# The opening of a hybrid decoder step on eight cores: own columns first, half of the query chunks later, key banks one by one

## The chip, the cores and the metric

One Trainium2 chip, one program on all 8 cores. Each core owns 128 of the 1024 prompt rows and one of the 8 sample sequences (8 rows). The metric is the device time of the slowest core, in microseconds. Three runs of the kernel before gave 514.47, 515.63 and 517.15, so a median of 515.63.

## The reference

One layer: RMSNorm, one input projection whose 3072 columns are q, k, v of a stick-breaking head group (SB, 8 heads of 64) and q, k, v of a dilated-window group (DIL, 8 heads), attention for the prompt and against caches for the sample, per-group norm, output projection, MLP with squared ReLU, norms.

```python
proj = _rmsnorm(x, g) @ w                    # x: (rows, 1024), w: (1024, 3072)
# SB:  a = exp(log_sigmoid(z) + exclusive reversed cumsum of log_sigmoid(-z)), strictly causal
# DIL: three dilations (128,1) (512,4) (2048,16), softmax each, mixed by their denominators,
#      with a T5 bias table: 32 buckets x 8 heads, looked up by distance
mixed = concat(rmsnorm(o_a), rmsnorm(o_b)) @ w_out
x = x + mixed;  x = x + square(relu(rmsnorm(x) @ w_up)) @ w_down
```

The mixture of dilations is computed as one softmax whose logits get the logarithm of how many dilations reach a distance (the "log counts").

## The kernel before

Everything is laid out with features on the partitions. The prompt's keys and values are needed for all rows up to the core's own, so each core projects k and v for T = 1032 columns, in three banks of BANK = 344 columns; the last 136 columns (OWN0 on) are the core's own 128 rows and its 8 sample rows. Queries are needed for these 136 alone.

The projection runs in chunks of 128 output columns. The `Plan` (L66) writes out one order of steps, and each of the five engines walks the same list and issues its own part of each step, so within an engine the order is fixed. Chunks 0 to 7 are the queries (4 SB, then 4 DIL), chunks 8 to 23 keys and values. A query chunk is one item of 8 fp32 products (two instructions each, L585). A key or value chunk is three items, one per bank, each of 24 products of 344 columns (L594): weights and x are both split into a high and a low part and three of the four cross terms are summed. ScalarE makes the high part of the weights (`split`, L894), GpSimd the low part (L491), or VectorE for the first key chunk (L1088). Two PSUM slots take the items in turn, so item i waits for the eviction of item i-2 by VectorE (`evict`, L1164 to L1184), which also multiplies by the inverse root.

The x columns come as twelve groups of two feature blocks and one bank (`load_x`, L406), in a ring of four buffers: ScalarE makes the high part (L901) and squares them (L909), VectorE the low part (L1154), GpSimd adds the squares up (L513, L515), TensorE sums them over the partitions (L840), ScalarE takes the root of each bank (L916), VectorE inverts it (L1093). The own columns are loaded first (L422) and squared by GpSimd (L530), summed at L847 and gained at L1140. All of these loads are issued by SyncE in program order: own columns, then query weights (`load_query`, a ring of four) alternating with x groups, then small tables whose elements lie scattered (L411 to L416), key weights.

After the chunks begin the keys, the list carries numbered places ("halves": two per item of a key or value chunk), at which attention steps are put: `sk`/`dk` are sample scores against gathered keys (L687), `kturn` their transposition (L1232), `pick` the bias table by a one-hot product (L829) which VectorE adds to the log counts (L1114), `score` the prompt scores (L612), `turn` and `value` the rest of a pair of heads (L631, L644). In a DIL pair a product of one row of ones with a row of large negatives marks the columns ahead of the prompt's start (L617); `dilated` on VectorE (L1200) then takes the scores and the bias, which lies in `at_stay`, loaded at L354. GpSimd issues the gathers of cache rows (L505) from a ring of three buffers.

The dense stage follows when all items are done: 36 weight pieces of 1 MB, with TensorE busy throughout.

Of the kernel before, what the change touches and what calls it, by code (L numbers as in the profile page):

```python
# [6 lines left out]
F32 = mybir.dt.float32  # L7
# [9 lines left out]
P = 128  # L17
# [21 lines left out]
QUARTERS = 4  # L39

# [8 lines left out]
DU = 5  # L49
# [14 lines left out]
PROMPT_AT = [(9, 20, 18), (17, 32, 30), (28, 44, 42), (40, 50, 48), (54, 68, 66), (64, 80, 78), (75, 92, 90), (86, 95, 94)]  # L64


class Plan:


    def __init__(self):  # L70
        q = [("q", k, j) for k in (SB, DIL) for j in range(PAIRS)]
# [3 lines left out]
        self.first_item = {}  # L75
        n = 0
        for c, (what, k, j) in enumerate(self.chunks):
            self.first_item[c] = n
            n += 1 if what == "q" else 3
        self.items = n  # L80
        self.chunk_of = {x: c for c, x in enumerate(self.chunks)}

# [5 lines left out]
        for j in range(PAIRS):  # L88
            for pp, k in ((j, SB), (PAIRS + j, DIL)):
# [15 lines left out]
                for part in range(1 if final else 2):  # L105
                    put(value, "value", pp, part)
        for n in range(16 + DU):
            put(3 + 2 * n, *(("sk", n) if n < 16 else ("dk", n - 16)))

            if n + 2 < 16 + DU:  # L110
                put(4 + 2 * n, "kturn", n + 2)
        put(2, "kturn", 1)
        for turn in range(2):
            put(5 + 2 * turn, "pick", turn)
# [30 lines left out]
        for c in range(len(self.chunks)):  # L145
            self.steps.append(("chunk", c))
            for b in range(1 if self.chunks[c][0] == "q" else 3):
                i = self.first_item[c] + b
                for half in range(2):
                    self.steps.append(("half", c, b, half))  # L150
                    if half:
                        self.steps.append(("item", c, b))
                    if i >= 2 * PAIRS:
                        self.steps += after[2 * (i - 2 * PAIRS) + half]
        for m in range(2 * (self.items - 2 * PAIRS), 120):
            self.steps += after[m]
# [5 lines left out]
    def last_item(self, what, k, j):  # L162
        c = self.chunk_of[what, k, j]
        return self.first_item[c] + (0 if what == "q" else 2)


def attention_stage(nc, cx, a, t, first, u, d, ps, plan):
# [23 lines left out]
    bias_loaded = sem("bias_loaded")  # L191
# [4 lines left out]
    misc = [s for s in steps if s[0] in ("vturn", "sv") or s in (("so_new", SB), ("natural", SB), ("squares", SB))]  # L196
# [1620 lines left out]
```

## Time and profile before

| | us |
|---|---|
| median of three runs | 515.63 |
| the profiled execution: its own time | 518.64 |
| its span on the slowest core (core 7) | 517.1 |
| spans of the eight cores, fastest and slowest | 502.0 to 517.1 |
| TensorE busy of the span | 462.2 |
| VectorE, ScalarE, GpSimd busy | 204.8, 132.8, 89.4 |

The page gives busy time by engine, forty slices of the span with the granted clock of TensorE and the DMA rate, the chain that ended last, and the costliest groups of instructions. Times here are from the start of the span. The span is what lies between the first and the last instruction of a core; the run's own time is 1.5 us more.

### The profile page before, as it was taken

Reading aid. Unit: us, or ns where it says so; the run is one execution under the profiler, and the core shown is the slowest. Engines: PE = TensorE matmul, PEld = TensorE weight load, DVE = VectorE, ACT = ScalarE, POOL = GpSimd, SP = SyncE. Lnnn points to the kernel's source line nnn. Section 1 sums busy time; section 2 is a strip of 40 time slices with the busy share of each in tenths; the row PEclk is TensorE's granted clock in tenths of the full one; section 3 lists DMA queues with packets and bytes.
Section 4 is the critical chain, followed back from the end, with each engine's and each line's share of the span. In section 5 each row is a group of like instructions: output and inputs, shape, how many; then the busy total and the mean of one; then the engine's idle time right before and its main releaser. Section 6 shows DMA issues by size and latency. Waiting matters only on the chain. (4 is left out here: it accounts for less than half of the span.)

```text
span 517.1 us, 11243 instructions; the slowest of 8 cores (502.0 to 517.1 us)
## 1 busy us (share of the span) xinstructions
PE 462.2 (89%) x4210; PEld 419.4 (81%) x4210; DVE 204.8 (40%) x388; ACT 132.8 (26%) x268; POOL 89.4 (17%) x76
## 2 busy tenths in 40 slices
PE   0559488979999999999999999998699999999995
PEld 0549467867988988888889788796699999999995
DVE  1468379585848827224042332621212222200002
ACT  1255240516344242304142032242131000000001
POOL 1154452322212320142233111000000000000000
PEclk9978878999999999999999999999789999999999
DMA  6583955535373563353977456032999999997001
GB/s 154 123 287 118 222 167 182 164 84 194 82 247 117 176 204 50 121 169 95 276 172 229 120 164 156 1 89 77 319 337 340 335 341 342 362 298 273 2 1 43
DMA packets 29564, 93.46 MB, mean 181 GB/s; under 512 B 7065, under 2 KB 14361, under 8 KB 24602
## 3 DMA queue, kind: packets, MB, share of 16 engines
q1 hardware_dynamic: 23882, 74.92, 46.5%
q0 software_dynamic: 4656, 17.30, 11.5%
q10 hardware_dynamic: 976, 0.53, 0.5%
q8 instruction: 36, 0.59, 0.5%
q14 instruction: 14, 0.11, 0.1%
HBM read 90.94 MB, written 10.16 MB: 196 GB/s over the span
## 5 line engine op out<-in xcount | busy, mean ns | idle before, releaser
L594 PE MATMUL both_acc<-pr_x_parts,pr_w_hi 128*128 128x344 f32 x768 | 191.6, 334 | 8.2 <-DVE at_KT L1184 8.2
L594 PEld LDWEIGHTS both_acc<-pr_x_parts,pr_w_hi 128*128 128x128 f32 x768 | 131.7, 192 | 18.0 <-issue 15.9
L594 PE MATMUL both_acc<-pr_x_parts,pr_w_lo 128*128 128x344 f32 x384 | 123.4, 324 | 0.0
L594 PEld LDWEIGHTS both_acc<-pr_x_parts,pr_w_lo 128*128 128x128 f32 x384 | 73.3, 191 | 0.2
L491 POOL TENSOR_TENSOR pr_w_lo<-pr_w_raw,pr_w_hi 128x1024 fp32r<-128x1024 f32 x15 | 37.0, 2464 | 91.1 <-ACT pr_w_hi L894 91.0
L941 ACT ACTIVATE at_wT<-at_turned 128x512 f32<-128x512 f32 x32 | 19.1, 598 | 74.2 <-PE at_turned L631 74.2
L1184 DVE TENSOR_TENSOR at_VT<-both_acc,pr_root 128x344 f32<-128x344 f32 x24 | 12.2, 509 | 48.4 <-PE both_acc L594 43.9
L585 PE MATMUL both_acc<-at_kT,qu_w_query 128*128 128x136 f32 x128 | 19.7, 324 | 11.9 <-DMA qu_w_query<-in_w_in 7.8
L1564 ACT ACTIVATE de_square<-de_x 128x136 f32<-128x136 f32 x8 | 2.1, 308 | 108.9 <-DVE de_x L1576 108.9
L1538 PE MATMUL de_third<-de_h,de_w 128*128 128x136 f32 x256 | 30.0, 279 | 0.0
L1538 PEld LDWEIGHTS de_third<-de_h,de_w 128*128 128x128 f32 x256 | 29.8, 190 | 0.0
L585 PEld LDWEIGHTS both_acc<-at_kT,qu_w_query 128*128 128x128 f32 x128 | 19.4, 233 | 12.4 <-issue 12.2
L1232 DVE STREAM_TRANSPOSE at_kT<-at_ring 128x1024 f32<-128x1024 f32 x21 | 25.9, 1233 | 3.6 <-DMA at_ring<-in_cache_sb_k,pr_k_rows 3.4
L505 POOL DMA_INDIRECT at_ring<-in_cache_sb_v,pr_v_rows x16 | 15.6, 972 | 54.2 <-PE at_sample L748 47.7
L1538 PE MATMUL both_scores<-de_x_gained,de_w 128*128 128x136 f32 x192 | 23.4, 279 | 0.0
L894 ACT ACTIVATE pr_w_hi<-pr_w_raw 128x1024 fp32r<-128x1024 f32 x16 | 17.0, 1063 | 24.0 <-PE both_acc L594 21.5
L505 POOL DMA_INDIRECT at_ring<-in_cache_sb_k,pr_k_rows x16 | 15.6, 976 | 43.3 <-DVE at_kT L1232 38.4
L1538 PEld LDWEIGHTS both_scores<-de_x_gained,de_w 128*128 128x128 f32 x192 | 22.8, 190 | 0.0
L1189 DVE TENSOR_TENSOR_SCAN at_stay<-at_stay 128x1024 f32<-128x1024 f32 x8 | 18.3, 2285 | 9.9 <-ACT at_stay L927 9.9
L631 PE MATMUL at_turned<-keep_consts,at_take 128*128 128x128 f32 x128 | 19.2, 273 | 1.3 <-DVE at_take L1192 1.3
L1154 DVE SCALAR_TENSOR_TENSOR pr_x_parts<-fi_x,keep_gains,pr_x_parts 128x344 fp32r<-128x344 f32 (+1 forms) x24 | 13.4, 605 | 17.1 <-ACT pr_x_parts L901 16.8
L926 ACT ACTIVATE at_take<-both_scores,pr_zb 128x512 f32<-128x512 f32 x16 | 11.0, 688 | 35.2 <-PE both_scores L612 30.5
(197 smaller groups left out, 628.7 us busy)
## 6 DMA issues: line engine op xcount, KB each, us to landing
de_w<-in_w_rest SPq DMA_DIRECT2D x36, 1024.0 KB, 13.6
pr_w_raw<-in_w_in SPq DMA_DIRECT2D x16, 512.0 KB, 5.0
qu_w_query<-in_w_in SPq DMA_DIRECT2D x8, 512.0 KB, 11.6
at_stay<-by_distance SPq DMA_DIRECT2D x8, 512.0 KB, 7.2
out<-in_win_k SPq DMA_DIRECT2D x8, 510.0 KB, 6.5
out<-in_win_v SPq DMA_DIRECT2D x8, 510.0 KB, 5.1
fi_x<-in_xT SPq DMA_DIRECT2D x8, 344.0 KB, 10.1
at_ring<-in_win_k SPq DMA_DIRECT2D x4, 512.0 KB, 4.2
```

What stands on the lines that cost most here:

```text
L491: pool.tensor_tensor(out=t["w_lo"][:, c % 2, :], in0=t["w_raw"][:, c % 2, :], in1=t["w_hi"][:, c % 2, :].bitcast(F32), op=ALU.subtract).th ...
L505: pool.indirect_dma_start(u["ring"][:, r % 3, :], None, src, bass.IndirectOffsetOnAxis(ap=rows, axis=0))\
L585: last = pe.matmul(acc[:, i % 2, 0:OT], w_query[:, c % NQ, kc * P:(kc + 1) * P], x_gained[:, kc, :], start=(kc == 0), stop=(kc == KC - 1))
L594: last = pe.matmul(acc[:, i % 2, 0:BANK], w[:, kc, :], x[:, kc, cols], start=(kc == 0 and part == 0), stop=(kc == KC - 1 and part == 2))
L631: last = pe.transpose(t_ps[:, b * P:(b + 1) * P], u["take"][:, h, x:x + P], t["ident"])
L894: act.activation(t["w_hi"][:, c % 2, :], t["w_raw"][:, c % 2, :], ACT.Copy).then_inc(hi_done, 1)
L941: act.activation(u["wT"][:, h, g * 4:(g + 1) * 4, :], t_ps[:, :].rearrange("p (c q) -> p c q", q=P), ACT.Copy)\
L1154: dve.scalar_tensor_tensor(out=x_lo[:, c, cols], in0=x_in[:, g % NX, i, 0:group_width(g)], scalar=t["gain"][:, c:c + 1], in1=x_hi[:, c, co ...
L1184: dve.tensor_tensor(dst, acc[:, i % 2, 0:BANK], root[:, cols], ALU.mult).then_inc(acc_out, 1)
L1189: dve.tensor_tensor_scan(back, back, back, 1.0, ALU.mult, ALU.bypass).then_inc(scanned, 1)
L1232: dve.transpose(u["kT"][:, n % 2, :, :].rearrange("p x (j k) -> p j x k", k=32), u["ring"][:, n % 3, :].rearrange("p (j x d) -> p j x d", ...
L1538: last = pe.matmul(out, w[:, c, k, :], x[:, k0 + k, :], start=(first and k == 0), stop=(last_part and k == KC - 1))
```

## The change

The order of chunks becomes: 4 SB queries, the first two key chunks, the first value chunk, then the DIL queries one at a time between the other SB key and value chunks. The first two key chunks run bank by bank together, in the order bank 2, bank 0, bank 1 (`FIRST_BANKS`). Own columns, the edge (bank 2 without the own columns) and the groups are stored in DRAM in the order in which they are loaded, so each partition reads one contiguous run. The own columns are squared by ScalarE, the edge's squares go straight to TensorE. The DIL query weights use the ring of the key weights. The padding of the DIL scores is added by GpSimd onto the bias instead of by products on TensorE. The log counts are three more rows of the one-hot table, so that the sum comes out of the product, and ScalarE copies it. The queries of the sample are spread into `pr_qd` through a product with the identity. Attention steps of the first halves move.

```diff
-PROMPT_AT = [(9, 20, 18), (17, 32, 30), (28, 44, 42), (40, 50, 48), (54, 68, 66), ...
+PROMPT_AT = [(12, 22, 20), (20, 33, 31), (30, 44, 42), (40, 50, 48), (56, 68, 66), ...
-        self.chunks = q + kv
+        self.chunks = [("q", SB, j) for j in range(PAIRS)] + kv[:3]
+        for j in range(PAIRS):
+            self.chunks += [("q", DIL, j), kv[3 + j]]
+        self.chunks += kv[3 + PAIRS:]
+        two = (PAIRS, PAIRS + 1)
+        self.items = [(c, 0) for c in range(PAIRS)] + [(c, b) for b in FIRST_BANKS for c in two]
...
-            put(3 + 2 * n, *(("sk", n) if n < 16 else ("dk", n - 16)))
+            m = 8 + (37 * n) // (15 + DU)
+            put(m, *(("sk", n) if n < 16 else ("dk", n - 16)))
...
+            sp.dma_start(x_own[:, :, :], a["x_last"]).then_inc(own_loaded, 16)
             load_query(0)
+            load_edge(0)
+            load_query(1)
+            load_edge(1)
+            load_weights(KEYS_AT)
+            load_query(2)
+            load_query(3)
+            load_small()
+            for g in range(GROUPS, 2 * GROUPS):
                 load_x(g)
+            load_weights(KEYS_AT + 1)
+            load_offsets()
             load_table()
+            for g in range(2 * GROUPS, 3 * GROUPS):
+                load_x(g)
...
+                if s[0] == "item" and s[1] > KEYS_AT and chunks[s[1]][0] == "q":
+                    sp.wait_ge(acc_done, plan.last_number[s[1]] + 1)
+                    load_weights(s[1] + 2)
...
+            def pad_bias(pp):
+                jj = pp - PAIRS
+                pool.wait_ge(pad_in, 16)
+                pool.wait_ge(bias_loaded, 32 * (jj + 1))
+                for h in range(2):
+                    x = u["stay"][:, h, 0:SEQ - OWN]
+                    last = pool.tensor_tensor(x, x, t["pad"][:, :], ALU.add)
+                last.then_inc(bias_padded, 1)
...
+                if s[0] == "turn" and s[1] >= PAIRS - 1 and s[2:] == (1, 1) and s[1] + 1 < 2 * PAIRS:
+                    pad_bias(s[1] + 1)
...
-                if k == DIL:
-                    for h in range(2):
-                        last = pe.matmul(s_ps[:, h, :], t["ones_b"][:, :], t["padb"][:, cols], start=False, stop=True)
...
+            def spread(k):
+                m_ps = free_bank(("spread", k))
+                if k == SB:
+                    pe.wait_ge(small_in, 32)
+                    pe.wait_ge(rooted, 2)
+                pe.wait_ge(acc_out, plan.last_item("q", k, PAIRS - 1) + 1)
+                for b4 in range(4):
+                    x = slice(b4 * 32, (b4 + 1) * 32)
+                    for qa in range(QUARTERS):
+                        last = pe.matmul(m_ps[qa * 32:(qa + 1) * 32, x], t["ident"][:, x],
+                                         u["qs"][:, k * PAIRS:(k + 1) * PAIRS, :].rearrange("p j t -> p (j t)"), start=True,
+                                         stop=True)
...
+            def add_edge_squares():
+                for c in range(KC):
+                    pe.wait_ge(squared, c // 2 + 1)
+                    last = pe.matmul(sums[0], t["ones"][:, :], square[:, c // 2, c % 2, 0:group_width(0)], start=(c == 0),
+                                     stop=(c == KC - 1))
+                last.then_inc(summed, 1)
...
             for s in steps:
+                for g in group_at.get(s, []):
+                    x_high_parts(g)
+                    if g % GROUPS == 1 and g > GROUPS:
+                        bank_root(g // GROUPS - 1)
                 if s == ("chunk", KEYS_AT - 1):
                     split(KEYS_AT)
+                    split(KEYS_AT + 1)
...
+                if s[0] == "pick":
+                    pick_up(s[1])
```

## Rows read from the trace of the kernel before

**Rows 1.** The page: span and line of busy times.
```profile
span 517.1 us, 11243 instructions; the slowest of 8 cores (502.0 to 517.1 us)
PE 462.2 (89%) x4210; PEld 419.4 (81%) x4210; DVE 204.8 (40%) x388; ACT 132.8 (26%) x268; POOL 89.4 (17%) x76
```

**Rows 2.** Waits of TensorE, 0 to 90 us: total, times, longest.
```profile
PE at_misc L847 <- POOL fi_square L530: 11.8, 1, 11.8
PE both_acc L594 <- DVE at_KT L1184: 8.2, 1, 8.2
PE both_acc L585 <- DMA qu_w_query<-in_w_in: 7.8, 1, 7.8
PE both_acc L585 <- DVE at_qs L1165: 4.1, 1, 4.1
PE at_misc L829 <- DVE fi_distances L1114: 1.7, 1, 1.7
PE both_scores L840 <- POOL fi_square L515: 0.8, 1, 0.8
```

**Rows 3.** Waits of TensorE, 85 to 420 us: the longest.
```profile
PE both_acc L816 <- DMA de_w<-in_w_rest: 2.7, 1, 2.7
```

**Rows 4.** Timeline of TensorE: start, duration, work, count, idle before.
```profile
11.77 3.96 PE L847 MATMUL at_misc<-fi_square,keep_ones 128*128 128x136 f32 x16 [11.77 <-POOL fi_square L530]
...
28.18 5.40 PE L585 MATMUL both_acc<-at_kT,qu_w_query 128*128 128x136 f32 x32 [7.81 <-DMA qu_w_query<-in_w_in]
...
43.69 3.87 PE L585 MATMUL both_acc<-at_kT,qu_w_query 128*128 128x136 f32 x32
...
47.72 2.95 PE L594 MATMUL both_acc<-pr_x_parts,pr_w_hi 128*128 128x344 f32 x16
...
74.24 0.63 PE L829 MATMUL at_misc<-fi_one_hot,fi_bias_parts 32*8 32x512 f32 x2
...
97.10 0.65 PE L687 MATMUL at_sample<-at_kT,pr_qd 128*32 128x64 f32 x32
97.69 0.58 PE L594 MATMUL both_acc<-pr_x_parts,pr_w_hi 128*128 128x344 f32 x2
```

**Rows 5.** Windows of 10 us: busy by engine, granted clock, DMA share, GB/s.
```profile
60.00:70.00 10.00, 2.96 (x10) 3.00 (x11) 4.63 (x6) 2.73 (x5) 1.70 (x2) 0.59 1.02 205
...
80.00:90.00 10.00, 8.29 (x67) 6.52 (x65) 9.56 (x15) 0.00 (x0) 1.72 (x2) 0.83 0.39 137
```

**Rows 6.** Groups of instructions by shape, 0 to 98 us: busy, mean ns, idle.
```profile
L901 ACT ACTIVATE pr_x_parts<-fi_x,keep_gains 128x344 fp32r<-128x344 f32 x16 | 8.4, 573 | 13.4 <-DMA fi_x<-in_xT 13.2
...
L909 ACT ACTIVATE fi_square<-fi_x 128x688 f32<-128x688 f32 x8 | 6.1, 763 | 4.7 <-PE both_scores L840 4.7
L491 POOL TENSOR_TENSOR pr_w_lo<-pr_w_raw,pr_w_hi 128x1024 fp32r<-128x1024 f32 x2 | 4.8, 2414 | 1.5 <-ACT pr_w_hi L894 1.5
L1093 DVE RECIPROCAL pr_root<-pr_root 128x344 f32<-128x344 f32 x2 | 4.6, 2300 | 0.0
...
L894 ACT ACTIVATE pr_w_hi<-pr_w_raw 128x1024 fp32r<-128x1024 f32 x3 | 3.2, 1059 | 2.5 <-DMA pr_w_raw<-in_w_in 2.5
```

**Rows 7.** Windows of the DMA engines: length, granted clock, busy share, GB/s.
```profile
2.00:6.00 4.00, 1.00 0.83 162
26.00:30.00 4.00, 0.50 1.00 345
```

**Rows 8.** DMA issues, 0 to 100 us: count, size, median us to landing.
```profile
keep_gains<-in_gains ACTq DMA_DIRECT2D x1, 16.0 KB, 1.9
```

**Rows 9.** Groups of TensorE by shape, whole span: busy, mean ns, idle.
```profile
L612 PE MATMUL both_scores<-at_KT,at_q 64*128 64x512 f32 x64 | 18.1, 641 | 0.0
...
L617 PE MATMUL both_scores<-pr_padb,pr_ones_b 1*128 1x512 bf16 x16 | 4.8, 379 | 0.0
```

**Rows 10.** Timeline of SyncE's issues: the second DIL pair's bias.
```profile
245.88 1.17 SPq L354 DMA_DIRECT2D at_stay<-by_distance  x2
```

**Rows 11.** Timeline of VectorE: first use of that bias.
```profile
258.62 1.22 DVE L1200 SCALAR_TENSOR_TENSOR at_take<-both_scores,at_stay 128x1024 f32<-128x1024 f32 x1 [4.04 <-DMA at_stay<-by_distance]
```

More of the change, by code:

```diff
@@ L39 @@
 QUARTERS = 4
+FIRST_BANKS = (2, 0, 1)
 DIST0 = WIN + TS - 1
@@ L144, in __init__ @@
         self.steps = []
[L145 to L155, printed above, removed]
+        started, m = set(), 0
+        for c, b in self.items:
+            q = self.chunks[c][0] == "q"
+            if c not in started:
+                for x in two if c == PAIRS else (c,):
+                    self.steps.append(("chunk", x))
+                    started.add(x)
+            for half in range(2):
+                self.steps.append(("half", c, b, half))
+                if half:
+                    self.steps.append(("item", c, b))
+                if not q:
+                    self.steps += after[m]
+                    m += 1
+        assert m == 96
+        for m in range(96, 120):
             self.steps += after[m]
@@ L597, in half_item @@
                     last.then_inc(acc_done, 1)
+            def spread(k):
[10 more added lines that the diff above has]
+                                         stop=True)
+                last.then_inc(small["spread", k][1], 1)
             def score(pp, p):
@@ new lines, in x_high_parts, with bank_root, pick_up @@
+                act.activation(square[:, g % NX, :, 0:w], x, ACT.Square).then_inc(squared, 1)
+            def bank_root(n):
+                act.wait_ge(summed, 2 * n + 1)
+                start, end = root_parts[n + 1]
+                act.activation(root[:, start:end], sums[n], ACT.Sqrt, bias=t["eps"][:, 0:1], scale=1.0 / D_MODEL)\
+                    .then_inc(rooted, 1)
+            def pick_up(turn):
+                for i, x, n in picks(turn):
+                    act.wait_ge(picked, i + 1)
+                    rows = slice(i % 4 * 32, i % 4 * 32 + HEADS)
+                    act.activation(fd[rows, i // 4, :], pick_banks[i % len(pick_banks)][0:HEADS, 0:n], ACT.Copy).then_inc(pick_out, 1)
@@ new lines, in decoder_step @@
+                    "x_edge": ([P, KC, OWN0 - 2 * BANK],)})
+                with ExitStack() as own:
+                    first.update(allot(own, "sbuf", "fi", {"own_square": ([P, KC, OT],)}))
+                first.update(allot(early, "sbuf", "fi", {
+                    "one_hot": ([35, TAB], F32R), "x_gained": ([P, KC, OT],), "distances": ([P, 2, 512],),
+                    "rel_bias": ([32, HEADS],), "bias_parts": ([35, 2, HEADS], F32R), "pages": ([P, PAGES], I32),
+                    "tried": ([P, 1],)}))
```

385 lines of the change are left out of this document (198 added, 187 removed).

## The prediction

> **What bounds the kernel now.** I read the page first: TensorE is busy 462.2 of 517.1 us, no other engine above 205 [rows 1]. So the time is TensorE's work plus its idle stretches. Next its waits: six of them before 90 us sum to 11.8 + 8.2 + 7.8 + 4.1 + 1.7 + 0.8 = 34.4 us [rows 2]; in all that follows up to the dense stage the longest is 2.7 us [rows 3]. The change lies where the idle lies. Then the timeline of the opening and the granted clock. Two query chunks are 32 instructions, 3.87 us at full clock and 5.40 us after the 7.8 us gap [rows 4], where the clock was 0.50 [rows 7], the lower of its two levels (1.2 GHz of 2.4). So a gap costs itself and some slow work behind it: the windows from 60 and from 80 us, with the 8.2 and the 1.7 us gap, show a mean of 0.59 and 0.83 [rows 5].
>
> The reference point is 97.69 us, when the third key or value chunk starts [rows 4]. I build the same point for the new kernel and settle what work stands on either side.
>
> **Prices.** Query chunk: 3.87 / 2 = 1.94 us. Own squares: 16 instructions of the same shape, 3.96 us before since they waited for GpSimd's squares, 1.94 when they don't. Item of 24 products: 16 take 2.95 [rows 4], of which some 0.4 is the last one's drain, so 0.16 each and 3.8 us per item. A sample score 0.65, a picked piece of 512 about 0.5 [rows 4]. A pair of prompt scores 18.1 / 16 = 1.13 [rows 9]. A full x group on ScalarE: 2 x 0.57 + 0.76 minus overlaps = 1.82; splitting a chunk's weights 1.06 on ScalarE and then 2.41 on GpSimd; inverting a bank's root 2.30 on VectorE [rows 6], about 1.45 for the 208 columns of the edge in proportion.
>
> **Transfers.** No row shows the opening's loads as they will be. At 2 to 6 us, with rows of 544 B for the own columns, the core moved 162 GB/s with its DMA engines 0.83 busy (195 if full); at 26 to 30 us 345 GB/s at 1.00, mostly 4 KB rows [rows 7]. The new loads read 2.7 to 4.3 KB per partition and stand with the weights' rows, so I take 300 GB/s and keep 200 and 345 as ends. The page "DMA: Bandwidth & Descriptors" of the Trainium skill (Specifications) puts the smallest transfer for full rate at 512 B; by that the old 544 B rows lose nothing and packing them buys nothing. The first stretch does not agree: 195 GB/s at full share against 345. By that rule the own columns would come at 10.9 us again and the gain below would be about 5 us smaller.
>
> With 1.1 us to the first issue and 2 us for the least load to land (1.9 for 16 KB [rows 8]), a load whose bytes add up to B MB lands at 3.1 + B / 0.3: own columns (0.56) 5.0, first query (1.08) 6.7, third (3.50) 14.8, fourth (4.03) 16.5, second key chunk (6.19, behind four x groups) 23.7.
>
> **The new opening, step by step.**
> - First query starts at 6.7, ends 8.7; own squares (ScalarE has them at 6.3) to 10.7; second query 12.7; the third waits for its weights to 14.8, the fourth ends at 18.7. Idle 6.7 + 2.1.
> - Key chunk 0, bank 2: 18.7 to 22.5. ScalarE's split of the edge (four small groups, 1.35 each, from 12) ends at 17.4, before it. Edge squares, 16 instructions of 208 columns, 1.94: 24.5.
> - Key chunk 1, bank 2, waits for its weights: landed 23.7, high part 24.8, low part 27.2. Idle 2.7, end 31.0; the queries' spread, like one sample score, 31.7.
> - Bank 0 needs ScalarE's four groups, which stand behind that split: 24.8 + 4 x 1.82 + a root 0.5 = 32.6, low part of the last 33.2. Only then does VectorE reach the eviction of the first item: invert 1.45, evict 0.65: 35.3, and the bank-0 item, two items later, waits for it. Idle 3.6. It ends at 39.1, with two sums of squares 39.7, and chunk 1 at 43.5.
> - Bank 1: ScalarE's root of bank 0 waits for those sums (39.7); two groups remain, 43.9. VectorE ends its low parts, inverts (2.3) and evicts at 46.6; TensorE waits for that. Idle 3.1. Item to 50.4, then sums, two sample scores, five pieces of the table: 54.9; item 58.7; third sample score and three pieces: 61.2.
>
> Idle is 18.2 against 34.4. A check by work: before, 97.7 - 34.4 = 63.3, of which I estimate 10.2 as slow clock and own squares waiting (2.0 on the squares, 1.5 on the row at 28.18, and that some five times over in the slow windows [rows 4, 5]); less four queries (7.8), scores and sample scores that now come later (2.5 + 1.3), two sums (0.6), plus edge squares and spread (2.6) is 43.5; above I have 43.0.
>
> **From there on.** Lead at the reference point: 97.7 - 61.2 = 36.5. Work still owed: four DIL queries 7.8, first pair's scores 2.5, two sample scores 1.3, second spread 0.65: -12.3. Off TensorE for good: 16 padding products, 4.8 [rows 9]. Together 29.0. Three things are taken back.
> - Clock: gaps of 2 to 4 us remain, and even the 1.7 us gap lies in a slow window [rows 2, 5]. Between none and four slow stretches at 1.5 each (5.40 against 3.87 [rows 4]): I take 3 us off.
> - Padding on GpSimd: two adds of 896 columns, by the 2.41 us for 1024 [rows 6] 4.2 us per DIL pair. For the second pair the bias was issued at 245.9 and VectorE used it at 258.6 after waiting 4.0 for it [rows 10, 11]; now it waits 4.2 more, about as much as TensorE has until its next scores. Other pairs have it loaded early. Queued behind the add on GpSimd are gathers of values. 0 to 6 us; I take 2.
> - Weights of the last SB value chunk are issued only when the DIL query before is done, and ScalarE waits for them one item later. 0 to 3; I take 1.
> The log counts cost TensorE nothing (one-hot rows 32 to 35 lengthen no product) and free VectorE of eight adds; eight copies go to ScalarE, which idles 74% of the span. The spread through TensorE saves VectorE copies that TensorE did not wait for. Extra loads (a 0.46 MB padding tile, four stores of the table for one) fall where TensorE waits for no load [rows 3]. All this at 0, bounds -1 to +2.
>
> 29.0 - 6 = 23.0 us. The profiled execution had a span of 517.1 and a time of 518.6, so 494.1 and 495.6 for the like of it; that execution lay 3.0 above the median 515.6, so the median becomes 492.6. I say 492.
>
> **Rivals.**
> - A, transfers stay slow. Speaks for it: eight cores load at once, and the opening moved 162 GB/s. Against: 345 at 26 us, also on eight cores. At 200 GB/s the second key chunk's weights land at 34.0 instead of 23.7, and all behind them shifts by 10.3: 503. The rule of the page on 512 B, which leaves the own columns at 10.9, gives 497 by itself and belongs here.
> - B, everything meshes: 345 GB/s (2.6 us earlier), no slow stretch (3), nothing given back (3): 484. For it: TensorE never waits long in the middle. Against: the two eviction waits stand in VectorE's own order and no transfer shortens them.
> - C, slower: GpSimd's padding holds the value gathers. GpSimd stands at its add from the last transposition of a pair until the bias has landed, and each gather behind it is due within two uses, some 13 us apart, less a landing of 6. If bias and add take 17 us counted from that step, each of three pairs loses 10 or more: 30 lost, 23 won: 523. It decides once the bias lands more than 12 us after the step. Against: it is issued ahead of the transpositions and took 12.7 us in all.
> - D, the idle only moves: ScalarE and VectorE, each with some 20 us of parts in series, fill the opening, and bank 0 and bank 1 wait twice as long as I have it (7 us more, with slow clock 10): 502.
>
> **Chances.** Forecast 0.58 (its own range 487 to 498), A 0.16, B 0.12, D 0.08, C 0.03, no gain since banks or tables come late in some other way 0.03. A measurement tells about 0.5% (2.6 us) from no change. Faster 0.94, same 0.02, slower 0.04. The range 482 to 504 takes in A, B and D and the bounds of the three items taken back.
>
> **What would show it.** First TensorE instruction at 6 to 8 us; L585 of the first two chunks without a long DMA wait; waits of 2 to 4 us at bank 0 and bank 1 released by VectorE's eviction; third chunk starting at 58 to 66 us; no L617; VectorE's first `dilated` of the second pair some 4 us behind the bias. I am wrong if the first instruction stays near 11 us, if a wait over 6 us stands before 60 us, or if TensorE's waits after 65 us sum to more than 10 us above those before.

## The result, and the profile after

The changed kernel takes 531.34 us (median of four runs, 529.22 to 537.58) against 515.05 beside it: ratio 1.030, 95% interval [1.0245, 1.0347]. Forecast was 492 us. The change makes the kernel 3% slower, and the range (482 to 504) doesn't hold the time. In some executions the cores of a die show a lower granted clock and take longer: ratios come from the other executions, and where these were too few I give medians over the cores whose granted clock was 0.95 or more.

The page of the changed kernel, profiled in a run of 529.22 us, answers to [rows 1]: TensorE is busy 4 us more, with 60 instructions more, and the span is 10.5 us longer.

```profile
span 527.6 us, 11305 instructions; the slowest of 8 cores (519.0 to 527.6 us)
PE 466.2 (88%) x4270; PEld 424.6 (80%) x4270; DVE 200.3 (38%) x357; ACT 137.7 (26%) x278; POOL 99.9 (19%) x76
```

The most useful cut of both traces is by the start of the prompt score pairs, each on its slowest core: up to the first pair, from the first to the fifth (the first DIL pair), from there to the last, and the rest. Windows, first of the kernel before (core 7), then of the changed one (core 1). Columns: stretch, length, busy time of PE, PEld, DVE, ACT, POOL with counts, granted clock, DMA share, GB/s.

```profile
1.10:90.20 89.10, 55.83 (x388) 50.14 (x388) 55.00 (x134) 29.47 (x57) 32.48 (x33) 0.87 0.66 181
90.20:228.10 137.90, 132.46 (x1459) 116.45 (x1458) 80.89 (x115) 51.23 (x102) 32.09 (x23) 1.00 0.46 142
228.10:324.10 96.00, 95.23 (x833) 80.60 (x832) 31.47 (x57) 25.72 (x44) 24.68 (x17) 1.00 0.63 177
324.10:517.10 193.00, 178.63 (x1535) 172.20 (x1534) 37.45 (x83) 26.40 (x65) 0.00 (x0) 0.97 0.63 212
```

```profile
1.10:73.60 72.50, 53.57 (x404) 47.15 (x404) 42.94 (x95) 34.54 (x67) 24.95 (x24) 0.93 0.60 182
73.60:237.10 163.50, 146.37 (x1559) 129.43 (x1558) 80.17 (x125) 51.25 (x102) 41.84 (x27) 0.94 0.55 153
237.10:338.20 101.10, 91.67 (x781) 78.91 (x780) 39.73 (x56) 25.45 (x44) 32.89 (x22) 0.95 0.54 149
338.20:527.60 189.40, 174.62 (x1531) 169.14 (x1530) 37.50 (x83) 26.48 (x65) 0.00 (x0) 0.98 0.62 213
```

Read down the lengths: 89.1 to 72.5, 137.9 to 163.5, 96.0 to 101.1, 193.0 to 189.4, that is -16.6 + 25.6 + 5.1 - 3.6 = +10.5. The opening was won, and the middle gave back more than all of it. By work alone the second stretch was to grow by some 6.5 us (four query chunks 7.8, a spread 0.65, less one slot, as it has 44 slots instead of 45, about 1.9). It has 25.6: idle time went from 5.4 to 17.1, and PE is busy 13.9 more, of which the clock (1.00 before, 0.94 after) is what exceeds the work.

The waits of TensorE in that stretch, changed kernel, core 1 (total, times, longest), where the kernel before had none above 1.7:

```profile
PE at_sample L754 <- DVE at_kT L1330: 6.4, 2, 6.0
PE both_acc L650 <- POOL pr_w_lo L532: 3.5, 1, 3.5
PE at_sample L754 <- DVE at_logit L1392: 3.1, 3, 2.2
PE both_acc L650 <- DVE at_KT L1282: 2.5, 1, 2.5
```

The opening in TensorE's timeline, core 1 (start, duration, work, count, idle before). The 8.94, the 5.58 and the 3.11 answer to the 11.8 and 8.2 of [rows 2]; the 7.8 in the middle of the queries is gone. The last line is the reference point of the prediction.

```profile
8.94 3.96 PE L639 MATMUL both_acc<-fi_x_gained,qu_w_query 128*128 128x136 f32 x16 [8.94 <-DVE fi_x_gained L1237]
12.70 3.17 PE L925 MATMUL at_misc<-fi_own_square,keep_ones 128*128 128x136 f32 x16
...
18.84 3.94 PE L639 MATMUL both_acc<-fi_x_gained,qu_w_query 128*128 128x136 f32 x32 [1.12 <-DVE at_qs L1263]
...
25.15 2.98 PE L917 MATMUL at_misc<-fi_square,keep_ones 128*128 128x208 f32 x16
...
30.67 0.55 PE L650 MATMUL both_acc<-pr_x_parts,pr_w_hi 128*128 128x344 f32 x2 [1.29 <-POOL pr_w_lo L532]
...
40.65 0.91 PE L650 MATMUL both_acc<-pr_x_parts,pr_w_hi 128*128 128x344 f32 x2 [5.58 <-DVE at_KT L1282]
...
55.06 0.55 PE L650 MATMUL both_acc<-pr_x_parts,pr_w_hi 128*128 128x344 f32 x2 [3.11 <-DVE at_KT L1282]
...
71.53 0.58 PE L650 MATMUL both_acc<-pr_x_parts,pr_w_hi 128*128 128x344 f32 x2
```

Ahead of the 5.58 stands VectorE's splitting of bank 0, and beside it GpSimd. Two timelines of the changed kernel, core 1, VectorE and then GpSimd:

```profile
28.41 10.04 DVE L1252 SCALAR_TENSOR_TENSOR pr_x_parts<-fi_x,keep_gains,pr_x_parts 128x344 fp32r<-128x344 f32 x8 [2.14 <-ACT pr_x_parts L992]
```

```profile
28.04 2.38 POOL L532 TENSOR_TENSOR pr_w_lo<-pr_w_raw,pr_w_hi 128x1024 fp32r<-128x1024 f32 x1 [25.77 <-ACT pr_w_hi L980]
31.21 1.69 POOL L554 TENSOR_TENSOR fi_square<-fi_square 128x688 f32<-128x688 f32 x1 [0.79 <-ACT fi_square L1003]
```

Eight instructions take 10.04 us; seen one by one (the view of one tile) they last 565 ns at least and 2384 at most:

```profile
L1252 DVE SCALAR_TENSOR_TENSOR pr_x_parts<-fi_x,keep_gains,pr_x_parts x8: 565/1234/2384, 28.4 to 37.9; 128x344 fp32r<-128x344 f32 x8
```

The middle's long wait, on TensorE, then VectorE ahead of it, then GpSimd at the same time:

```profile
165.58 1.08 PE L754 MATMUL at_sample<-at_kT,pr_qd 128*32 128x64 f32 x32 [6.01 <-DVE at_kT L1330]
```

```profile
152.64 2.29 DVE L1287 TENSOR_TENSOR_SCAN at_stay<-at_stay 128x1024 f32<-128x1024 f32 x1 [4.87 <-ACT at_stay L1025]
155.03 3.17 DVE L1290 TENSOR_TENSOR at_take<-at_take,at_stay 128x1024 f32<-128x1024 f32 x1
...
160.66 2.28 DVE L1287 TENSOR_TENSOR_SCAN at_stay<-at_stay 128x1024 f32<-128x1024 f32 x1
163.05 1.23 DVE L1290 TENSOR_TENSOR at_take<-at_take,at_stay 128x1024 f32<-128x1024 f32 x1
164.19 2.36 DVE L1330 STREAM_TRANSPOSE at_kT<-at_ring 128x1024 f32<-128x1024 f32 x2
```

```profile
154.67 2.45 POOL L532 TENSOR_TENSOR pr_w_lo<-pr_w_raw,pr_w_hi 128x1024 fp32r<-128x1024 f32 x1 [17.70 <-ACT pr_w_hi L980]
```

The product L1290 takes 3.17 us beside GpSimd's and 1.23 by itself: GpSimd's ends at 157.12, and 157.12 + 1.23 = 158.35 against an end at 158.20. So it stood still until GpSimd was done, and cost 1.94 us of the wait of 6.01: in e2_low, where GpSimd has nothing to do there, it takes 1.23 us and the wait is 4.07. The page "SBUF — State Buffer" of the Trainium skill (section "SBUF: two separate sides") says that VectorE, when it reads two operands from SBUF, and GpSimd take turns at one pair of ports, for a whole instruction. The trace agrees, here and at the 2384 ns: that instruction began at 28.41 and ended at 30.79, GpSimd's at 28.04 and 30.42.

The third stretch. TensorE waits 6.04 at the second DIL pair:

```profile
272.23 2.08 PE L683 MATMUL both_scores<-at_KT,at_q 64*128 64x512 f32 x4 [6.04 <-DVE at_take L1298]
```

VectorE's first use of its bias, changed kernel (answers to [rows 11]), then GpSimd, then SyncE's issue (answers to [rows 10]):

```profile
270.86 1.23 DVE L1298 SCALAR_TENSOR_TENSOR at_take<-both_scores,at_stay 128x1024 f32<-128x1024 f32 x1 [13.78 <-POOL at_stay L573]
```

```profile
266.96 3.73 POOL L573 TENSOR_TENSOR at_stay<-at_stay,pr_pad 128x896 f32<-128x896 f32 x2 [4.36 <-DMA at_stay<-by_distance]
```

```profile
255.11 1.44 SPq L373 DMA_DIRECT2D at_stay<-by_distance  x2
```

### The profile page after: what moved, and what is told of

It reads as the page before. It is cut to its first block and busy times, and to the rows that moved or that the text cites. A ratio compares the mean times of both kernels' runs of the same rounds, so it can differ in the third digit from the quotient of the medians.

```text
span 527.6 us, 11305 instructions; the slowest of 8 cores (519.0 to 527.6 us)
## 1 busy us (share of the span) xinstructions
PE 466.2 (88%) x4270; PEld 424.6 (80%) x4270; DVE 200.3 (38%) x357; ACT 137.7 (26%) x278; POOL 99.9 (19%) x76
## 3 DMA queue, kind: packets, MB, share of 16 engines
q0 software_dynamic: 4816, 17.58, 11.8%
## 5 line engine op out<-in xcount | busy, mean ns | idle before, releaser
L650 PE MATMUL both_acc<-pr_x_parts,pr_w_hi 128*128 128x344 f32 x768 | 196.2, 341 | 16.0 <-DVE at_KT L1282 11.2
L650 PEld LDWEIGHTS both_acc<-pr_x_parts,pr_w_hi 128*128 128x128 f32 x768 | 135.1, 197 | 27.6 <-issue 25.9
L650 PE MATMUL both_acc<-pr_x_parts,pr_w_lo 128*128 128x344 f32 x384 | 125.4, 329 | 0.0
L650 PEld LDWEIGHTS both_acc<-pr_x_parts,pr_w_lo 128*128 128x128 f32 x384 | 75.2, 196 | 0.0
L546 POOL DMA_INDIRECT at_ring<-in_cache_sb_v,pr_v_rows x16 | 17.0, 1060 | 64.0 <-PE at_sample L815 46.2
L546 POOL DMA_INDIRECT at_ring<-in_cache_sb_k,pr_k_rows x16 | 17.1, 1068 | 46.6 <-DVE at_kT L1330 42.3
L683 PE MATMUL both_scores<-at_KT,at_q 64*128 64x512 f32 x64 | 19.0, 672 | 6.0 <-DVE at_take L1298 6.0
L754 PEld LDWEIGHTS at_sample<-at_kT,pr_qd 128*32 128x32 f32 x672 | 11.2, 115 | 15.1 <-issue 14.9
L1282 DVE TENSOR_TENSOR at_KT<-both_acc,pr_root 128x344 f32<-128x344 f32 x24 | 12.2, 508 | 28.3 <-PE both_acc L650 28.1
L754 PE MATMUL at_sample<-at_kT,pr_qd 128*32 128x64 f32 x672 | 14.6, 230 | 9.0 <-DVE at_kT L1330 6.4
## 6 DMA issues: line engine op xcount, KB each, us to landing
qu_w_query<-in_w_in SPq DMA_DIRECT2D x4, 512.0 KB, 10.5
```

The lines of the kernel that those rows point to most:

```text
L546: pool.indirect_dma_start(u["ring"][:, r % 3, :], None, src, bass.IndirectOffsetOnAxis(ap=rows, axis=0))\
L650: last = pe.matmul(acc[:, i % 2, 0:BANK], w[:, kc, :], x[:, kc, cols], start=(kc == 0 and part == 0), stop=(kc == KC - 1 and part == 2))
L683: last = pe.matmul(s_ps[:, h, :], u["q"][rows, pp, :], u["KT"][rows, k_slot(pp), cols], start=True, stop=(k == DIL or p == 0))
L754: last = pe.matmul(out[h * 32:(h + 1) * 32, :], t["qd"][:, k, x, :], keys[:, x, :], start=(b == 0), stop=(b == 1 and stop))
L1282: dve.tensor_tensor(dst, acc[:, i % 2, 0:BANK], root[:, cols], ALU.mult).then_inc(acc_out, 1)
```

## The experiments

Every ratio is against the kernel before on the same chip; times of two experiments come from different chips, so small differences between them say little. "First score" is the start of the first prompt pair, "middle" the time from there to the fifth; medians over the cores are 86.6 and 137.9 before, 72.2 and 164.0 in the changed kernel.

**e1_pads**: padding by TensorE again.

```
- pad_bias(...) on GpSimd; dve.wait_ge(bias_padded, j + 1)
+ pe.matmul(s_ps[:, h, 0:w], t["ones_b"], t["pad"][0:1, ...], start=False, stop=True)
```

> The changed kernel with one part undone: the padding of the DIL scores is added by 16 products on TensorE again, and GpSimd adds nothing to the bias. Theory 1 (in the middle, queues that run in order hold TensorE, the padding first among them): the 6.0 us wait of the second DIL pair's second scores falls to under 3 us, the slow stretch behind it goes, and against 4.8 us of work that comes back the median falls by 0 to 5 us (531.3 to 526 to 531). Rival 2 (the loss is in the opening and in the query chunks; the padding is worth its 4.8 us): 4 to 5 us slower, 536.

Measured: 523.78 us, ratio 1.0158 [1.0044, 1.0272]. The stretch from the fifth to the last pair is 91.2 us instead of 96.9, the middle unchanged (163.6). So GpSimd's padding costs some 5.7 us there, net of the products that it saves: the wait at the second DIL pair, 6.04 on the slowest core, is 2.34 on the slowest core of this run and absent on most others. This part of the change is a loss in the new schedule.

**e2_low**: GpSimd's low part of each chunk's weights one chunk ahead.

```
- low_at["item", plan.kv_chunk[n - 1], ...] = plan.kv_chunk[n]
+ low_at["chunk", plan.kv_chunk[n - 1]] = plan.kv_chunk[n]
```

> The changed kernel, but each key or value chunk's weights are split one chunk ahead, as in the kernel before, instead of one or two items ahead (the one chunk whose weights arrive too late for that excepted). Theory 1: the 3.5 us wait of TensorE for GpSimd's low part at the second SB key chunk of the middle (94.7 us) goes, with the slow stretch behind it (clock 0.68 in that window): 4 to 6 us faster, 526. Rival 2: that wait is only moved to the next eviction by VectorE: under 1.5 us.

Measured: 526.5 us (525.21 to 527.45), 1.0198 [1.0084, 1.0312]. The middle is 161.2 us instead of 164.0. The wait of 3.53 for the low part did not go: on the cores read, one of 2.77 for VectorE's eviction stands in its place, so that wait was worth 0.8 us by itself. The larger part came at 166 us, where GpSimd no longer stands beside VectorE (core 1, VectorE, then TensorE):

```profile
156.08 1.23 DVE L1290 TENSOR_TENSOR at_take<-at_take,at_stay 128x1024 f32<-128x1024 f32 x1
```

```profile
164.69 1.08 PE L754 MATMUL at_sample<-at_kT,pr_qd 128*32 128x64 f32 x32 [4.07 <-DVE at_kT L1330]
```

On some cores a new wait of 2.64 came at 139 us.

**e3_adds**: GpSimd's adds of the groups' squares cut to one or two columns (so the sums leave most of the squares out).

> The changed kernel with GpSimd's adds of the x groups' squares cut from 688 and 344 columns to 2 and 1, so that these sums are left out. It tells whether VectorE's low parts of bank 0 (8 pieces in 10.0 us, where a piece alone takes 0.57) are slow because GpSimd works beside them. If so: 10.0 falls to 5 to 7 us (the split of the second key chunk's weights still stands beside them), the 5.6 us wait at bank 0 to about 2, and the time by 4 to 6 us. If they are slow for lack of ScalarE's high parts, all of this stays.

Measured: 526.51 us, 1.0223 [1.0061, 1.0385]. VectorE's splitting of bank 0, beside a GpSimd that has only the weights' low part left (core 7 of this run):

```profile
27.53 4.80 DVE L1252 SCALAR_TENSOR_TENSOR pr_x_parts<-fi_x,keep_gains,pr_x_parts 128x344 fp32r<-128x344 f32 x6 [3.14 <-ACT pr_x_parts L992]
32.69 1.06 DVE L1252 SCALAR_TENSOR_TENSOR pr_x_parts<-fi_x,keep_gains,pr_x_parts 128x344 fp32r<-128x344 f32 x2 [0.37 <-ACT pr_x_parts L992]
```

Eight in 5.9 us instead of 10.04, and of these one stood 2.36 us beside the low part. The two engines do hold each other up in the opening: the first score comes at 66.8 instead of 72.2, and the wait of some 5.5 us at bank 0 is 2.4 or less on the cores read.

**e4_space**: sample scores at slots 6 + 2n instead of 8 + 37n//20.

> The changed kernel with the sample scores two halves apart from the sixth on, instead of 1.85 apart from the eighth on. Theory 1: the 6.0 us wait of a sample score for VectorE's transposed keys at 165.6 us comes from the closer spacing, as a transposition falls behind the scans of a pair; it falls to under 2 us, 4 to 6 us faster. Rival 3 (the wait comes from VectorE being slowed beside GpSimd and stands wherever a scan meets a transposition): it moves, and the time changes by under 2 us.

Measured: 546.76 us, 1.0575 [1.0293, 1.0857]: the expectation failed, by its sign. The first score moved from 72.2 to 82.0 and the middle from 164.0 to 170.2. The count of sample scores ahead of the first pair is three in both kernels; they only stand earlier (slots 6, 8, 10 instead of 8, 9, 11). The first now waits 6.1 us for VectorE's turn of its keys (core 4, at 55 us), where the changed kernel has no wait of a sample score, and the first product of the bias table waits another 2.4.

**f1_three, f2_four**: f1 is e1 + e2 + 24 fp32 products on a tile of ones ahead of the first query; f2 also lets TensorE sum the groups' squares with no add on GpSimd.

```
+ for _ in range(24): pe.matmul(ps["o"][:, 0:P], t["ones"], t["ones"], start=True, stop=True)
```

> The changed kernel with three things at once: padding by TensorE again, weights split one chunk ahead, and 24 products on a constant tile ahead of the first query chunk, while TensorE would wait for the own columns. The first two gave 7.5 and 4.8 us alone. The third tells whether TensorE starts slow: the first query chunk took 3.96 us for 16 instructions in both kernels' first work although the record of the clock says full speed there, twice the 1.94 of later chunks. If it starts slow, the chunk falls to about 2.0 and the own squares from 3.17 to 1.94. Theory 1: 531.3 - 7.5 - 4.8 - 3 = 516. If the waits take each other's place (rival 2): 520 to 524.

> The same, and the squares of the x groups summed by TensorE alone (four products for each pair of groups, put where it waits for the evictions of the first key chunks), so GpSimd adds nothing in the opening and the result stays whole. Leaving the adds out gave 4.8 us. Theory 1: 2 to 5 us below the kernel with three, 511 to 514. If the products lengthen the opening by as much (16 products more of 0.3): no gain.

Measured: f1 521.39 us, 1.0127 [1.0044, 1.0211]; f2 516.56 us (11 runs), 1.0041 [0.9997, 1.0086]. By the ratios the four edits take back some 13 of the 15 us. f1 came out as its rival had it, not at 516: the single gains don't add up. The first products of f1, core 2:

```profile
1.70 8.10 PE L933 MATMUL at_o<-keep_ones 128*128 128x128 f32 x48 [1.70 <-DVE pr_zero L1240]
9.63 2.02 PE L637 MATMUL both_acc<-fi_x_gained,qu_w_query 128*128 128x136 f32 x16
11.49 2.02 PE L928 MATMUL at_misc<-fi_own_square,keep_ones 128*128 128x136 f32 x16
```

Sixteen products that take 3.96 us as TensorE's first work take 2.02 behind others. The products on ones bought nothing by themselves: they last to 9.8 us, and the first query, whose weights landed at 7.1 on this core, stands behind them; the first score of f1 is at 72.1, that of e1 at 71.8. In f2 on core 4 the opening has little idle left (62.4 of 65.7 us busy, but 8.5 of these are the products on ones), its first score is at 67.4, and its middle still takes 158.8.

**f3_shift**: one sample score moved from slot 33 to 34.

> The changed kernel with one sample score moved by one half (the fifteenth, from 33 to 34), away from the second scan of the third pair. If the 6.0 us wait at 165.6 us is the meeting of three transpositions with two scans in VectorE's order, it falls to 2 to 4 us and the time by 2 to 4 us (528). If VectorE's order has nothing to do with it: no change.

Measured: 529.98 us, 1.0282 [1.0201, 1.0364]; the wait remained, 5.79, and another came, 3.67 on one core and less on the others. The score that waits is the one after, and its turn of keys was not moved.

**f4_bpads**: the kernel before with GpSimd's padding alone.

> The kernel before with one part of the change alone: the padding of the DIL bias by GpSimd instead of 16 products on TensorE. Theory 1: the wait of the second DIL pair is VectorE held by bias landing plus add (3.7 us), so it appears here as well: a wait of 3 to 6 us of TensorE at the second pair's second scores; 4.8 us saved, as much or more lost: 0 to +4 us against the kernel before. Rival 2: 4 to 5 us faster than the kernel before.

Measured: 516.51 us against 514.13, 1.0039 [1.0005, 1.0073]. Sixteen products of TensorE less and no gain: a wait of 3.67 came at the second DIL pair (core 2). In the old schedule the padding is no gain and at most a small loss (0.4%); in the new one it is the 5.7 us of e1.

**g1_odd, g3_even**: the slots' parity. g1 is the changed kernel with sample scores at 7 + 2n, g3 the kernel before with 4 + 2n instead of 3 + 2n.

```
- put(3 + 2 * n, "sk" or "dk")   - put(4 + 2 * n, "kturn", n + 2)   - put(2, "kturn", 1)
+ put(4 + 2 * n, "sk" or "dk")   + put(5 + 2 * n, "kturn", n + 2)   + put(3, "kturn", 1)
```

> The changed kernel with one thing altered: sample score n stands in slot 7 + 2n (always the slot behind the second half of an item, as in the kernel before with 3 + 2n) instead of 8 + 37n//20 (which falls on the slot between the two halves for nine of twenty); the turn of the keys for it stays one slot later. My theory: in the slot between the halves VectorE meets its two sample scans (3.2 us) ahead of the eviction of the item, in the other slot behind it, and four of the eight pairs of scans fell on the wrong one. By it the waits for evictions between 120 and 240 us shrink from 2.5 + 6.0 + 2.2 to under 3 together and the time falls by 5 to 10 us, to 521 to 526. Rival density (37/20 slots apart instead of 2): it also falls, since spacing becomes 2, so this run alone does not tell them apart; the kernel of before with even slots does. Rival lead lost to something else: no change, 529 to 533.

> The kernel before with one thing altered: every sample score and every turn of its keys one slot later (4 + 2n, 5 + 2n instead of 3 + 2n, 4 + 2n), so that the scores stand between the halves of an item; their number and spacing are the same. Theory of the slot's parity: VectorE now scans ahead of every eviction; TensorE waits for evictions of 1 to 6 us at several of the eight, 8 to 18 us slower, 523 to 533. Rival density: spacing is unchanged, so no change, within 2 us of before.

Measured: g1 532.94 us, 1.0343 [1.0276, 1.041], middle 164.1: nothing. g3 510.03 us, **0.988 [0.9793, 0.9968]**: faster where the theory said slower. The parity theory fell twice. In g3 the first score comes at 78.5 instead of 86.6 and the middle takes 136.0 instead of 137.9. Most of the 8.1 us is not the edit's: the first product of the first key chunk, which stands ahead of every step that the edit moves, starts at 42.2 instead of 47.1 (medians of the cores), that is 4.9 us earlier. In f4_bpads, with the slots of the kernel before, it starts between 38.8 and 50.0, core by core, so the loads ahead of it vary that much. From there to the first score it is 36.3 instead of 38.6 us. So the traces give the edit 2.3 + 1.9 = 4.2 us, and the ratio leaves room for 2 to 11. The edit of three lines still beats both kernels. Three sample scores stand ahead of the first pair in both, one slot later in g3; as in e4, the later place is the better one.

**g2_five, g4_six**: f2 with g1's slots; the same with the second key chunk's weights issued ahead of bank 0's groups.

> The changed kernel with the four edits of f2_four (padding by TensorE, weights split one chunk ahead, warm products, squares of the groups summed by TensorE alone) and the odd slots of g1_odd. Theory of parity: f2_four had waits of 2.8, 2.5, 3.7 and 2.2 us for VectorE between 87 and 192 us on an undisturbed core; two or three of them go: 506 to 512, faster than before by 0.5 to 1.5%. Rival lead lost to something else: as f2_four, 514 to 518.

> g2_five with the second key chunk's weights issued ahead of the four groups of bank 0 instead of behind them. ScalarE splits those weights before it comes to the groups, so the groups wait for weights that land last. Theory: the third chunk starts about 3 us earlier, 503 to 510, and 2 to 3 us below g2_five. Rival: the last groups' transfers end at the same time whatever the order, no change against g2_five.

Measured: no ratio; medians over the cores of the spans 512.7 and 510.9 against 506.6 before (f2: 509.0 against 505.9). The slots don't help f2 either. The weights' order brings the first score from 70.1 to 67.2, and the middle is as long as ever (163.1, 164.2).

**h3_after, h1_turns, h2_all**: prompt pairs moved so that their scans miss the delayed query chunks, on the changed kernel and on f2; h2 is h1 with the weights' order of g4 and slots 8 + 2n.

```
- PROMPT_AT = [(12, 22, 20), (20, 33, 31), (30, 44, 42), ...
+ PROMPT_AT = [(15, 25, 23), (22, 33, 31), (33, 44, 42), ...
```

> The changed kernel with the prompt scores of the first three pairs at slots 15, 22, 33 instead of 12, 20, 30 (their values and turns of values moved with them). Theory of the query chunks: a delayed query chunk gives TensorE 2 us of work in place of 3.8 while VectorE has 3.5 + 3.5 + 1.2 us of scans, products and turns ahead of the next eviction; with the scans falling behind the query chunk the waits at about 123 and 166 us (2.5 and 6.0) go or fall under 1.5 each and the time falls by 5 to 9 us, to 522 to 526. Rival: VectorE is simply full there and the waits move to other evictions: 529 to 533.

> f2_four (padding by TensorE, weights split one chunk ahead, warm products, squares by TensorE alone) with the prompt scores moved as in h3_after. Theory of the query chunks: its waits of 2.8, 2.5 and 3.7 us go: 505 to 511, faster than before. Rival, waits move: 514 to 518.

> h1_turns with the second key chunk's weights issued ahead of the groups of bank 0, and the sample scores at slots 8 + 2n. In g4_six the weights' order brought the third chunk and all behind it forward (first scores 66.6 against 70 to 72 us). Theory: another 2 to 5 us, 502 to 508. Rival: the even slots, which made the kernel before faster and the changed one with 6 + 2n slower, put VectorE's scans ahead of the evictions at the query chunks again: 512 to 520.

Measured: medians over the cores 520.2, 511.4 and 508.0 against 506.9 before (h3 took 524.77 us in its fastest run). h2 has a ratio, 1.0028 [0.9946, 1.011]. In h3 the middle falls to 155.1 and the first score comes 6.2 later (78.4), but the first score is itself three slots later (about 5.7 us), and both numbers move by that; what is left is the net, 2.7 us. The rival of the expectation holds: the waits at 123 and 166 us are gone and these stand in their place, with four of 1.0 to 2.1 besides (TensorE, core 3):

```profile
162.60 0.46 PE L665 MATMUL at_misc<-at_qs,keep_consts 128*32 128x32 f32 x32 [3.83 <-DVE at_qs L1263]
...
169.44 0.65 PE L754 MATMUL at_sample<-at_kT,pr_qd 128*32 128x64 f32 x32 [3.04 <-DVE pr_qd L1442]
```

**h4_bwarm**: g3_even with the warm products.

> g3_even (the kernel before, sample scores one slot later) with 24 fp32 products on a tile of ones ahead of the first query. Theory of the cold start: own squares and first query chunk take 2.0 us each instead of 3.96 and 3.9, and nothing behind waits for a load that comes no earlier, unless the third query's weights do: 1 to 4 us faster than g3_even, 506 to 510. Rival: the later loads (8 us wait) take the gain, no change against g3_even.

Measured: medians over the cores 501.9, against 499.5 for g3: no gain. The run could not test the own squares, since in this kernel they stand ahead of the steps, and the 24 products were put behind them (core 6):

```profile
11.49 3.96 PE L847 MATMUL at_misc<-fi_square,keep_ones 128*128 128x136 f32 x16 [11.49 <-POOL fi_square L530]
15.25 5.97 PE L851 MATMUL at_o<-keep_ones 128*128 128x128 f32 x48
```

The first four query chunks then run without a wait and at full speed (64 instructions in 7.65 us), but start at 21.06 us, and the first key chunk starts no earlier (42.3, in g3 42.2).

**j1_twice, j2_twice**: the products of the four delayed query chunks made twice, on the changed kernel and on f2.

```
+ for kc in range(KC):
+     if half == 0 and not early:
+         pe.matmul(acc[:, i % 2, 0:OT], w_q[:, kc * P:(kc + 1) * P], x_gained[:, kc, :], start=(kc == 0), stop=(kc == KC - 1))
```

> The changed kernel with the products of the four delayed query chunks made twice: 16 more products of 136 columns each, 1.94 us at full clock, 7.8 us more work in all, the result the same. Theory of too little cover: the waits behind a query chunk (2.5 and 6.0 us at about 123 and 166, 3.5 at 95) shrink by what the chunk is longer, and with them the slow clock: the time rises by 0 to 3 us only, to 531 to 534. Rival, the waits do not depend on the cover: the time rises by the full 7 to 9 us, to 538 to 540.

> The same doubling on f2_four, whose three waits in the middle, 2.8, 2.5 and 3.7 us, all stand right behind a delayed query chunk. Theory of too little cover: they fall to 0.8, 0.5 and 1.8 us, and the median over the undisturbed cores rises from 508.5 by 1 to 3 us. Rival: it rises by 7 to 9 us, to 516 to 517.

Measured: the ratio of j1, 1.0231 [0.9988, 1.0475], is too wide to decide, and j2 has none. On cores 4 and 5 the middle of j1 takes 164.9 and 163.2, against 162.9 and 163.9 on the same cores of the changed kernel; that of j2 159.5 and 159.3, against 158.8 and 161.3 for f2. **7.8 us of added work cost between -2.0 and +2.0 us**, no more than the cores differ among themselves. Two things paid for it. On core 4 of j2 against f2 idle time fell from 13.7 to 9.7 us, and busy time rose by 4.7 instead of 7.8, as the granted clock of the stretch rose from 0.96 to 0.98. Two waits of f2, core 4, each right behind a delayed query chunk:

```profile
87.68 0.55 PE L647 MATMUL both_acc<-pr_x_parts,pr_w_hi 128*128 128x344 f32 x2 [2.77 <-DVE at_VT L1284]
...
112.45 0.55 PE L647 MATMUL both_acc<-pr_x_parts,pr_w_hi 128*128 128x344 f32 x2 [2.48 <-DVE at_KT L1284]
```

and the same places in j2, core 4, with the second set of products ahead:

```profile
85.10 2.02 PE L640 MATMUL both_acc<-fi_x_gained,pr_w_raw 128*128 128x136 f32 x16
88.03 0.55 PE L651 MATMUL both_acc<-pr_x_parts,pr_w_hi 128*128 128x344 f32 x2 [0.92 <-DVE at_VT L1288]
...
112.81 0.56 PE L651 MATMUL both_acc<-pr_x_parts,pr_w_hi 128*128 128x344 f32 x2 [0.62 <-DVE at_KT L1288]
```

The later product starts at 88.03 instead of 87.68, with 2 us more work done before it, and the first score had come 0.3 later too. There VectorE sets the time, not TensorE. In j1 the same two places fall from 3.53 to 1.69 (there for GpSimd's low part) and from 2.47 to 0.62. The wait at 155 us (3.72 in f2, 3.71 in j2), and its like in j1 (6.01 and 6.00), does not change: it stands ahead of the query chunk, not behind. So too little cover explains two of the three waits, not the third.

## Why the prediction was wrong

- **First work and transfers.** Forecast first instruction 6.7 us, when the first query's weights were to land; measured 8.94. These weights were issued at 1.52 and took 7.2 us, so they landed at 8.7; VectorE's gained columns, which the row names, were there from 7.7 (on core 6 the row names the weights). The own columns, 544 KB, took 6.0 us and came at 7.1, forecast 5.0; the second key chunk's weights came at 26.6 (issued 10.51, 16.1 us), forecast 23.7. By the prediction's own sum that is some 263 GB/s where it took 300. The sentence on the 512 B rule of the Trainium skill (page "DMA: Bandwidth & Descriptors", Specifications) left the own columns at 10.9; they came at 7.1, but what was loaded beside them changed as well (before, tables of scattered elements from 3.74 us on), so no run shows what packing alone is worth. Rival A does not hold at its 34.0, though a quarter of its way was gone.
- **Idle of the opening.** 8.94 + 1.12 + 1.29 + 5.58 + 3.11 = 20.0 us, forecast 18.2, before 34.4. This term held, though the wait at bank 0 was 5.58 for 3.6, since VectorE stood beside GpSimd.
- **Reference point.** Forecast 61.2 us, measured 71.5. As idle is 1.8 more, the missed term is busy time: 51.5 instead of 43.0. Its parts: the first query chunk 3.96 and own squares 3.17 where the sum has 1.94 each, 3.3 together (f1_three shows both at 2.02); edge squares, 208 columns wide, 2.98, where the sum gave them the price of 136 columns, 1.94, so 1.0; and the slow clock behind the two waits, 0.50 and 0.66 in the windows below, some 4 us by an estimate from this timeline (twelve products take 3.6 us at 40.65 and 1.9 at full speed). The sum had no such term ahead of the reference point. The price of own squares was wrong as argued: the 3.96 of [rows 4] was a slow TensorE, not a wait for GpSimd. There GpSimd's squares ended at 13.4, and TensorE went on at four instructions in 0.5 us until 17.3, through the own squares into the first query chunk, and then at seven. The check by work repeated the error on both sides, and so agreed.
- **From the reference point on, and the three things taken back, 6 us.** This is the step that failed most. The forecast span was 494.1 us, the measured one 527.6: of the 33.5 missed, 10.3 had been lost by the reference point and 23.2 behind it. From there on I summed TensorE's work and set VectorE's at nothing. The middle grew by 25.6 us where work says 6.5. The clock: -3 was forecast for none to four slow stretches of 1.5; between 90 and 280 us alone four windows of 10 us show it (0.68, 0.66, 0.66, 0.66; the one from 200 us is not shown below), some 13 us of full speed by estimate, where the kernel before ran at 1.00. The padding: forecast a gain of 4.8 less 2; e1 shows a net loss of 5.7 in the stretch of the DIL pairs. VectorE: no term at all. A delayed query chunk takes one of the two accumulators (the PSUM slots) and gives 2 us of cover instead of 3.8; j1 and j2 show it for two waits.
- **The rivals.** C named the right piece, GpSimd's padding, with a wrong mechanism and price: value gathers did not wait; TensorE waited for the bias, issued at 255.11 behind a wait of SyncE for the weights' low part, landed at 266.96. D, the idle only moves, was nearest: it moved, but out of the opening into the middle, and I had looked for it in the opening alone. Of the signs that I set, three missed: the first instruction (8.94 for 6 to 8), the wait at bank 0 (5.58 for 2 to 4) and the third chunk (71.5 for 58 to 66). Of the signs of being wrong one came true: TensorE's waits behind 65 us and up to the dense stage sum to 26 us on the slowest core, before to 9, leaving out the 8.2 that ended at 67.

The clock in five windows of the changed kernel, core 1 (columns as above):

```profile
40.00:45.00 5.00, 4.35 (x15) 4.14 (x15) 4.09 (x12) 0.00 (x0) 1.70 (x3) 0.50 0.99 314
55.00:60.00 5.00, 4.94 (x47) 3.93 (x48) 3.05 (x9) 0.00 (x0) 2.81 (x6) 0.66 0.27 73
90.00:100.00 10.00, 6.47 (x30) 6.23 (x30) 7.06 (x11) 1.21 (x4) 6.30 (x4) 0.68 0.71 213
160.00:170.00 10.00, 4.42 (x51) 4.28 (x52) 9.22 (x18) 1.46 (x5) 0.00 (x0) 0.66 0.29 79
270.00:280.00 10.00, 7.77 (x44) 5.78 (x45) 7.89 (x7) 0.84 (x2) 4.04 (x3) 0.66 0.35 86
```

In the window from 160 VectorE is busy 9.22 of 10 us and TensorE 4.42: the engine with 38% of the span is the bound for those 10 us.

**What stays open.** Of the wait of 6.01 at 166 us e2 explains 1.94. Why the other 4.07 stand where they do is only read from the order: the turn of the keys for that sample score stands behind both scans of the third pair. No run moved that turn alone. What of g3's gain is the edit's is read from one trace of each kernel, and no single wait names it. And f2 with all four edits only equals the kernel before: its lead of 15 us or more at the first score goes in the middle, of which j2 explains 5 us by the two waits.

## What to carry to other kernels

Work taken out of an opening has to be put somewhere: price it there against every engine that it meets, and count the accumulators that it takes, not only its own microseconds. A short item between long ones shortens the cover of the engine that evicts; doubling its products on purpose and finding the next product where it was shows that the other engine is the bound there. Compare the same stretches in both traces, and look first whether two traces already differ ahead of the edit: in g3 more than half of the lead at the first score did. Before a rebuild, move the small pieces by one slot: here three lines gained 1.2% (interval 0.3 to 2.1%) and the rebuild lost 3%.

## What the runs showed of the hardware

- TensorE's first products run at half speed, 3.96 us for sixteen against 2.02 behind others, while the granted clock of that window reads 1.00. The page "TensorE: Matmul & The Clock Gate" of the Trainium skill (Part 1) says that an idle TensorE stands at 1.2 GHz; the durations agree, the clock record of this stretch does not. In f1_three the work put ahead to pass that stretch outlasted the first load and bought nothing.
- A VectorE instruction with two inputs in SBUF waits for a whole GpSimd instruction: 3.17 instead of 1.23 us, 2384 instead of 565 ns. With GpSimd's adds cut the eight splits took 5.9 us instead of 10.04. In this kernel one with a single large input did so too, 2.72 instead of 0.75 us, beside GpSimd's weights of 252.22 to 254.59 (core 1):

```profile
250.36 0.75 DVE L1324 TENSOR_SCALAR at_take<-at_take,at_den_inv 128x1024 f32<-128x1024 f32 x1
...
252.43 2.72 DVE L1324 TENSOR_SCALAR at_take<-at_take,at_den_inv 128x1024 f32<-128x1024 f32 x1
```
